# Moving rows of a two-layer decoder stored backwards and read with step -1, at another byte place in each sublayer

### What does this kernel compute?

```python
for i in range(DEPTH):                       # DEPTH = 2
    g = norm_gains[i]
    j = i // 2
    y = swiglu(rms_norm(h, g[0]), ffn_w_gate[i, 0], ffn_w_up[i, 0], ffn_w_down[i, 0])
    h = h + 0.5 * rms_norm(y, g[1])
    u = rms_norm(h, g[2])
    if i % 2 == 0:
        y = mixer_ab(u, ab_w_in[j], ab_conv_w[j], ab_a_log[j], ab_dt_bias[j], ab_out_norm[j], ab_w_out[j])
    else:
        y = mixer_cd(u, cd_w_in[j], cd_sinks[j], cd_w_out[j])
    h = h + rms_norm(y, g[3])
    y = swiglu(rms_norm(h, g[4]), ffn_w_gate[i, 1], ffn_w_up[i, 1], ffn_w_down[i, 1])
    h = h + 0.5 * rms_norm(y, g[5])
return h[:, N_META:]
# swiglu(x, w_gate, w_up, w_down) = (silu(x @ w_gate) * (x @ w_up)) @ w_down, hidden width 2816
```

### What does the change do?

`u_hi`, `u_lo`, `hid_hi`, `hid_lo` and the mixer's `mix_hi`, `mix_lo` become views with step -1: the writers (ScalarE and VectorE) store token 0 at the highest address, and the matmuls read the row downwards, so the products and their order stay. The shift within a row takes other values by sublayer: the lowest byte of a row of 272 tokens lies at 64, 128, 192, 0 and 64 modulo 256 for the inputs of sublayers 0 to 4, and at 0, 128 and 192 for the first three hiddens. The last hidden (`hid_3`) keeps step 1 and its shift.

```diff
-U_AT = (0, 0, 0, 0, 0, 192)
-HID_AT = (0, 0, 0, 128)
+U_AT = (0, 64, 128, 192, 0, 192)
+HID_AT = (192, 64, 128, 128)
...
-        def parts(name, rows_, where, shift):
+        def parts(name, rows_, where, shift, back=True):
 
             both = at(name, [P, 2 * rows_ * ROW], F32R, where)[:, :].rearrange("p (z k c) -> p z k c", z=2, c=ROW)
             cols = slice(shift // 4, shift // 4 + T)
-            return both[:, 0, :, cols], both[:, 1, :, cols]
+            return tuple(both[:, z, :, cols][:, :, ::-1] if back else both[:, z, :, cols] for z in range(2))
...
-        hidden = [parts(f"hid_{f}", KF, hid_place, shift) for f, shift in enumerate(HID_AT)]
+        hidden = [parts(f"hid_{f}", KF, hid_place, shift, f < 3) for f, shift in enumerate(HID_AT)]
...
-        mix_hi = at("mix_hi", [P, HR, ROW], F32R, mix_place)[:, :, 0:T]
-        mix_lo = at("mix_lo", [P, HR, ROW], F32R, mix_place + HR * ROW * 4)[:, :, 0:T]
+        mix_hi = at("mix_hi", [P, HR, ROW], F32R, mix_place)[:, :, 0:T][:, :, ::-1]
+        mix_lo = at("mix_lo", [P, HR, ROW], F32R, mix_place + HR * ROW * 4)[:, :, 0:T][:, :, ::-1]
```

### What did one profiled run look like?

One profiled execution on the slowest core, in us unless ns is written; L12 is line 12 of the kernel. 1 busy time (PEld: TensorE's weight loads), 2 busy tenths in 40 slices (PEclk: granted clock), 3 DMA queues, 4 the chain that ended last, 5 costly groups with the idle time before them and its releaser, 6 DMA issues.

```text
span 1081.8 us, 19375 instructions
## 1 busy us (share of the span) xinstructions
PE 1069.1 (99%) x8599; PEld 1040.2 (96%) x8599; DVE 704.9 (65%) x780; ACT 545.2 (50%) x635; POOL 1.6 (0%) x13
## 2 busy tenths in 40 slices
PE   9999999999999999999999999999999999999997
PEld 8999999999999999999999999999999899999986
DVE  6755654488997777665547765564488868766552
ACT  5644443477555765433545634334465766544441
POOL 0000000000000000000000000000000000000000
PEclk9999999999999999999999999999999999999999
DMA  9656556858751445655553655455643344666451
GB/s 316 198 186 189 185 169 165 162 117 193 149 167 45 154 143 172 191 164 176 176 188 119 207 183 182 160 180 181 195 142 117 117 134 161 194 192 212 160 175 40
DMA packets 173072, 180.02 MB, mean 166 GB/s; under 512 B 7508, under 2 KB 165804, under 8 KB 172988
## 3 DMA queue, kind: packets, MB, share of 16 engines
q1 hardware_dynamic: 172668, 177.66, 54.3%
q10 hardware_dynamic: 320, 1.11, 0.3%
HBM read 177.05 MB, written 1.71 MB: 165 GB/s over the span
## 4 chain that ended last, share of the span: by engine, by line
PE 88%; DVE 6%; ACT 2%; DMA 2%; issue 1%; SPq 0%; DVEq 0%; ACTq 0%
PE ps L1819 23%; PE ps L1821 23%; PE ps L1820 23%; PE ps L1925 5%; PE ps L1908 2%; PE ps L1910 2%; PE ps L1909 2%; PE ps L1856 2%; PE ps L1892 1%; PE ps L1853 1%; PE ps L1857 1%; PE ps L2050 1%; DMA a_dram<-dN 1%; DVE w_lo L1195 1%; ACT w_hi L733 1%
## 5 line engine op out<-in xcount | busy, mean ns | idle before, releaser
L1819 PE MATMUL ps<-u,w_hi 128*128 128x272 f32 (+1 forms) x1648 | 472.4, 287 | 1.4 <-DVE w_lo L1195 1.0
L1821 PE MATMUL ps<-u,w_hi 128*128 128x272 f32 (+1 forms) x1648 | 468.5, 284 | 0.0
L1820 PE MATMUL ps<-u,w_lo 128*128 128x272 f32 x1296 | 371.4, 287 | 0.0
L1195 DVE TENSOR_TENSOR w_lo<-raw,w_hi 128x2048 fp32r<-128x2048 f32 (+1 forms) x129 | 285.7, 2237 | 80.2 <-ACT w_hi L733 80.2
L1819 PEld LDWEIGHTS ps<-u,w_hi 128*128 128x128 f32 x1648 | 310.2, 188 | 3.5 <-ACT yT L862 1.2
L1821 PEld LDWEIGHTS ps<-u,w_hi 128*128 128x128 f32 x1648 | 310.2, 188 | 0.0
L733 ACT ACTIVATE w_hi<-raw 128x2048 fp32r<-128x2048 f32 (+1 forms) x129 | 240.2, 1871 | 124.6 <-PE ps L1821 122.9
L1820 PEld LDWEIGHTS ps<-u,w_lo 128*128 128x128 f32 x1296 | 244.1, 188 | 0.3
L1821 PE MATMUL ps<-hid,w_hi 128*128 128x272 f32 x528 | 151.3, 287 | 0.0
L1819 PE MATMUL ps<-hid,w_hi 128*128 128x272 f32 x528 | 151.3, 286 | 0.0
L1820 PE MATMUL ps<-hid,w_lo 128*128 128x272 f32 x528 | 151.3, 286 | 0.0
(11 more groups left out here) (353 smaller groups left out, 1182.4 us busy)
## 6 DMA issues: line engine op xcount, KB each, us to landing
raw<-ffn_w_up SPq DMA_DIRECT2D x33, 1024.0 KB, 5.4
raw<-ffn_w_gate SPq DMA_DIRECT2D x32, 1024.0 KB, 5.4
raw<-ffn_w_down SPq DMA_DIRECT2D x24, 896.0 KB, 5.0
raw<-ab_w_in SPq DMA_DIRECT2D x16, 1024.0 KB, 14.0
raw<-ffn_w_down SPq DMA_DIRECT2D x12, 1024.0 KB, 5.1
raw_far<-ffn_w_gate SPq DMA_DIRECT2D x11, 1024.0 KB, 5.1
raw_far<-ffn_w_up SPq DMA_DIRECT2D x11, 1024.0 KB, 5.3
raw<-cd_w_in SPq DMA_DIRECT2D x9, 1024.0 KB, 5.5
```

The lines of the kernel that those rows point to most:

```text
L1195: dve.tensor_tensor(dst, src, w_hi[:, n % NW, 0:rows(n) * CB].bitcast(F32), ALU.subtract)\
L1819: pe.matmul(o, wh, rhs_hi[:, kk, tok], start=first and kk == 0, stop=False)
L1820: pe.matmul(o, wl, rhs_hi[:, kk, tok], start=False, stop=False)
L1821: ins = pe.matmul(o, wh, rhs_lo[:, kk, tok], start=False, stop=last and kk == rows(n) - 1)
```

### What were the times without the change?

| | before |
|---|---|
| time, median of 2 runs | 1083.81 us |
| span of the profiled execution | 1081.8 us |
| PE busy | 1069.1 us (99%), 8599 matmuls |
| VectorE (DVE) busy | 704.9 us (65%) |
| ScalarE (ACT) busy | 545.2 us (50%) |
| share of the chain that ended last | PE 88%, DVE 6%, ACT 2%, DMA 2%, issue 1% |

### Did it help?

Run time went up by 1.2%.

The changed kernel takes 1096.61 us (2 runs, 1096.58 to 1096.64) against 1083.81 us: 12.8 us more, a ratio of 1.0118 (95% interval 1.0089 to 1.0147). The span of the profiled execution went from 1081.8 to 1094.9 us, with the same instructions in the same order on every engine.

What follows compares the result with a forecast made beforehand. TensorE was taken to bound the kernel in the projections. 1083.8 us plus 4 us for the places, with at most 1 us for backward stores, was rounded down to 1087 us; range 1064 to 1130.

Steps and rivals of the forecast that it cites:

- TensorE bounds the kernel, and only the 6 to 10 ns beside the columns can move: Projections: TensorE busy without a gap; only each matmul's time beyond its columns can change, on about 6,200 and 1,350 matmuls.
- The backward stores: Writers of input rows and hidden pairs: nearly all covered by matmuls, no more than 1 us at the starts of sublayers.
- The read runs at the same pace downwards: Moving rows of the matmuls: same bytes touched in the same runs, so turning the direction was given no cost.
- The places shift the excess by a nanosecond or so, some better, others worse: Moving rows at new places, by sublayer: on average half a nanosecond worse per matmul, 4 us in all.
- Half a nanosecond on 7,500 matmuls: All matmuls on moved rows: average slowdown from the new places, 7,500 x 0.5 = 4 us.
- a way to a faster end: All 272-column matmuls fall to the last sublayer's 6.4 ns excess: 20 us less, about 1063 us; faster by over 2% 0.12.
- a rival: 272-column matmuls: excess doubled by meeting the weight load, 60 us more, about 1144 us; slower by over 2% 0.28.

### Why was the prediction right in its verdict and low in its sum?

**The main cause.** The kernel before read its moving rows upwards (step 1), from 64 bytes below the weight blocks modulo 256; in the last sublayer that holds for the high weight parts, the low ones lie 64 bytes below the rows. In sets of 48 matmuls of 272 columns, run alone, that was the fastest of the four standings tried: 123.3 ns from one matmul to the next, against 125.4 to 126.5. The change gives it up twice, by direction and by place, and the SwiGLU projections that stream the activations run at a slower pace: in the stretches read, 272-column matmuls of the gate and up projections went from 123.0 to between 124.4 and 125.3 ns, the 256-column ones of the last sublayer from 113.1 to 117.8 ns. With the direction alone turned, at the old place, the kernel took 1098.1 us; with the new places alone, read upwards, 1102.3 us; with both 1096.6 us, against 1083.8 us. Rows and weights moved together by 128 bytes left it at 1083.5 us.

**"TensorE bounds the kernel, and only the 6 to 10 ns beside the columns can move": right.** PE stayed without a gap at a granted clock of 1.00, all other instructions and the writers' times (505, 495, 636 and 706 ns) stayed, and sets of 48 matmuls with no other engine at work show the same paces. The counts were a little high (the trace has some 6,140 of 272 columns and 1,250 of 256 on the moved rows, not 6,200 and 1,350), which changes nothing. The backward stores cost nothing, as the prediction nearly had it.

**"The read runs at the same pace downwards": wrong, and it was the step that failed.** It rested on the idea that the same bytes in the same runs must take the same time. With the rows back at 64 and only the direction turned, the kernel lost 14.2 us. In sets run alone, 272 columns took 123.3 ns up and 125.0 down, 256 columns 113.5 up and 117.9 down. At 512 columns, and at 128, the two directions were equal once a set was under way (233.4 and 233.3 ns, 111.7 and 111.7), so it isn't a fixed cost of a downward matmul, nor one by the column.

**"The places shift the excess by a nanosecond or so, some better, others worse": wrong in size, in "some better" and in being a separate term.** None was better. Upwards, 0 and 192 cost some 3 ns for 272 columns (126.5 against 123.3) and 128 some 2; downwards, 64, 128 and 0 lie between 124.4 and 125.4 ns. So the terms don't add: 14.2 + 18.4 us would be 32.6, and the two together cost 12.8. A downward read does not reach the best pace, but it doesn't reach the worst either.

**The size.** Half a nanosecond on 7,500 matmuls was to be 4 us; 12.8 us are 1.7 ns on 7,500. The largest miss is the last sublayer: its 113.1 ns was taken for a way to a faster end (all matmuls might fall to it), when it was the pace with the most to lose. Its gate and up projection, 1,056 matmuls, took 4.6 us longer, more than a third of the whole. The time still lay within 2% and in the range, which allowed for a rival: that a downward read, or another place, meets the weight load more often and doubles the excess of 9.7 ns. The runs bear out that weights and direction matter, not that they meet as that rival says; the excess rose by 1.4 to 2.3 ns, and by 4.7 in the last sublayer. That the forecast came so near is in part luck: it gave the direction nothing and the places 4 us, each alone cost three to five times that, and only together do they cost less than either.

**What the Trainium skill states.** The Trainium skill, page "SBUF — State Buffer", section "A bandwidth-pool intuition that's wrong (but worth ruling out)", gives TensorE a second, independent read port for LDWEIGHTS beside that of the moving operand. If the two ports never held each other up, the place of the weights could not change a matmul's pace. Here it did: with the moving rows of 272 columns untouched at 64, weights at 128 give 123.3 ns and weights at 0 give 126.5 ns. The measurement decides for this kernel's float32r matmuls. The Trainium skill's page "TensorE: Matmul & The Clock Gate", section "LDWEIGHTS (loading the stationary operand)", puts a load at its columns divided by 1.2 GHz, which is 106.7 ns for 128 columns. The trace agrees: the loads' durations are 188 ns for 128 columns and 108 ns for 32, so 80 ns for 96 columns or 0.83 ns each, and matmuls of 128 moving columns came 111.7 ns apart with the wide block and 60.2 with the narrow one.

**What stays open.** Why a standing of 64 bytes below is the fast one is not shown, nor why a downward read finds the favoured pace at none of the places tried. With a weight block of 32 columns, whose load is 80 ns shorter, upward matmuls of 272 columns took 123.8 to 124.8 ns at all four places: the lead went, and no place won it, which does not fit a row that merely waits for the load. For 256 columns the narrow block made the place indifferent but not the direction (113.3 to 113.8 ns up, 117.7 to 118.3 down), so the weight load isn't the whole of it. And 256 columns upwards, at the same standing of 64 below, took 113.5 ns with rows at 64 and weights at 128 but 117.7 with rows at 192 and weights at 0.

### What carries over to other kernels?

Where float32r matmuls run back to back and a weight block takes about as long to load as a row to stream (here about 112 ns beside 113), the standing of the moving rows to the weight blocks modulo 256 bytes is worth measuring: here it was worth up to 3 ns in 123, while at 512 columns, up at 64 and at 0 and down at 64, all took 233 to 235 ns. Change both parts of such a layout one at a time, since their costs don't add, and judge a pace by the time from one matmul to the next, for the duration of one (287 to 288 ns here) barely shows it. Here the stage that ran nearest to its columns' own time (113.1 ns for 106.7) lost most by the move.

### What did the runs show that had not been expected?

- The pace of a matmul depended on where its weights lie: 272 columns upwards at 64 took 123.3 ns with the weight blocks at 128 modulo 256 and 126.5 ns with them at 0.
- Sixteen columns cost more than themselves here: upwards, 272 columns took 123.3 ns and 256 columns 113.5 ns, 9.8 ns apart where 16 columns at 2.4 GHz are 6.7 ns.
- Downward stores by ScalarE and VectorE took the time of upward ones to within 2 ns in 706.
- Float32r matmuls of 512 columns came 233 to 235 ns apart in both directions, about 20 ns over the 213.3 ns of their columns.
